# A hybrid decoder layer on eight cores: rows of tile 2 loaded ahead of the residual blocks, new engine orders, and an earlier opening of the weights' queue

## The diff under test

It touches four things. The list of loads in GpSimd's queue has another order. That queue is opened when row block 0 has landed instead of block 1. SyncE issues the rows of tile 2 (blocks 10 to 13) and the sample group's pooling state ahead of the residual blocks of tile 0. And the lists of all five engines are new throughout, with the same steps in another order and with other PSUM banks: attention of tile 0 begins with its first block of queries instead of the second, and parts of tile 2's projection stand ahead of tile 1's. Of the lists only the beginnings are shown.

```diff
-LOADS = [('w', 2), ('c', 0), ('w', 0), ('x', 9), ('x', 4), ('w', 3), ('w', 1), ('w', 4), ('x', 5), ('w', 6), ('w', 5),
-         ('wp', 0), ('x', 6), ('x', 7), ('w', 7), ('x', 8), ('w', 8), ('wo', 0), ('wo', 1), ('wo', 2), ('wo', 3),
+LOADS = [('c', 0), ('w', 0), ('x', 4), ('w', 3), ('w', 6), ('w', 4), ('x', 5), ('x', 6), ('w', 8), ('w', 1), ('x', 9),
+         ('x', 7), ('wp', 0), ('w', 5), ('x', 8), ('w', 2), ('w', 7), ('wo', 0), ('wo', 1), ('wo', 2), ('wo', 3),
          ('wo', 4), ('wo', 5), ('wo', 6), ('wo', 7)]
...
     "PE": """
-        warm.0.6 xt.0@0 warm.1.5 xt.1@1 warm.3.5 xt.2@2 warm.5.4 xt.3@3 z1.0.5@0 z.0.5 z1.0.0@1 z.0.0 z1.0.1@2
-        z.0.1 z1.0.4@3 nrm.0.0@0 z.0.4 z1.0.6@2 z.0.6 xt.4@0 nrm.0.6@3 z1.0.2@1 z.0.2 z1.h.2@0 z.h.2 z1.h.1@3
...
+        warm.0.6 xt.0@0 warm.1.5 xt.1@1 warm.3.5 xt.2@2 warm.5.4 xt.3@3 z1.0.0@0 z.0.0 z1.0.1@1 z.0.1 nrm.0.0@2
+        z1.0.7@3 z.0.7 xt.4@1 z1.0.6@2 z.0.6 nrm.0.7@0 z1.h.1@1 z.h.1 nrm.0.6@0 z1.0.9@1 z.0.9 z1.h.0@3 z.h.0
+        nrm.0.9@0 z1.0.8@2 z.0.8 xt.5@0 nrm.h.0@1 nrm.0.8@0 xt.6@1 z1.0.17@3 z.0.17 z1.0.2@0 z.0.2 sc.0.0
+        z1.0.3@1 z.0.3 xt.7@2 sc.0.1 ga1.0.0@0 ga.0.0 ga1.0.1@1 ga.0.1 ga1.0.2@2 ga.0.2 sc.0.2 pv.0.0 pv.0.1
...
     "ACT": """
-        xs.0 xs.1 xs.2 xs.3 z.0.5 xs.4 z.0.0 z.0.1 nrm.0.0 z.0.4 z.0.6 nrm.0.6 z.0.2 z.h.2 z.h.1 xs.5 z.0.8
-        z.0.3 z.0.7 nrm.0.8 nrm.0.7 z.h.0 nrm.h.0 z.0.9 xs.6 nrm.0.9 xs.7 ga.0.0 ga.0.1 z.0.14 ga.0.2 sc.0.2
-        xs.8 sc.0.3 z.0.15 z.0.17 z.0.16 xs.9 z.1.2 z.1.5 sc.0.4 xs.10 sc.0.5 z.1.9 z.1.15 z.1.16 xs.11 nrm.1.9
-        z.1.6 sc.0.6 nrm.1.6 sc.0.7 xs.12 sc.0.0 ga.0.3 z.1.1 xs.13 sc.0.1 xs.14 z.1.8 xs.15 nrm.1.8 z.1.7
...
+        xs.0 xs.1 xs.2 xs.3 xs.4 z.0.0 z.0.1 nrm.0.0 z.0.7 z.0.6 nrm.0.7 z.h.1 nrm.0.6 xs.5 z.0.9 xs.6 nrm.0.9
+        z.h.0 z.0.8 nrm.h.0 nrm.0.8 xs.7 z.0.2 sc.0.0 z.0.3 sc.0.1 xs.8 xs.9 z.0.17 ga.0.0 ga.0.1 ga.0.2 z.0.5
+        z.h.2 sc.0.2 z.0.4 sc.0.3 xs.10 sc.0.4 z.1.9 sc.0.5 xs.11 nrm.1.9 sc.0.6 ga.0.3 z.0.16 z.0.15 z.1.1
+        sc.0.7 z.1.16 z.1.17 z.0.14 xs.12 z.1.5 xs.13 z.1.14 z.1.4 xs.14 xs.15 z.2.8 nrm.2.8 z.2.0 nrm.2.0 z.2.7
...
     "SP": """
-        xr0 ld.10 sld ld.11 ld.12 ld.13 ld.14 out.0.1.1 ld.15 ld.16 ld.17 out.0.2.1 out.0.3.1 oldp old.0 old.1
...
+        ld.10 sld ld.11 ld.12 ld.13 xr0 ld.14 ld.15 ld.16 ld.17 out.0.0.1 out.0.1.1 out.0.2.1 out.0.3.1 oldp snk
...
-            pool.wait_ge(s_xb[1], 16)
+            pool.wait_ge(s_xb[0], 16)
```

More of the change, by code:

```diff
@@ L64 @@
     "PE": """
-        warm.0.6 xt.0@0 warm.1.5 xt.1@1 warm.3.5 xt.2@2 warm.5.4 xt.3@3 z1.0.5@0 z.0.5 z1.0.0@1 z.0.0 z1.0.1@2
-        z.0.1 z1.0.4@3 nrm.0.0@0 z.0.4 z1.0.6@2 z.0.6 xt.4@0 nrm.0.6@3 z1.0.2@1 z.0.2 z1.h.2@0 z.h.2 z1.h.1@3
-        z.h.1 z1.0.3@2 z1.0.8@1 z.0.8 z.0.3 z1.0.7@0 z.0.7 nrm.0.8@3 xt.5@2 nrm.0.7@2 z1.h.0@3 z.h.0 z1.0.9@1
-        nrm.h.0@2 z.0.9 ga1.0.0@2 nrm.0.9@0 ga.0.0 ga1.0.1@3 ga.0.1 ga1.0.2@0 ga.0.2 z1.0.14@1 z.0.14 sc.0.2
-        xt.6@2 z1.0.15@3 pp.0.0@1 xt.7@0 z.0.15 z1.0.17@2 z.0.17 sc.0.3 z1.0.16@1 z.0.16 sc.0.4 xt.8@0 pv.0.2
@@ L70 @@
[L70 to L94, removed]
@@ L95 @@
-        out1.3.1.0@0 out.3.1.0 out1.3.1.1@2 out.3.1.1 tr.3.3@3 out1.3.2.0@1 out.3.2.0 out1.3.2.1@0 out.3.2.1
-        out1.3.3.0@2 out.3.3.0 out1.3.3.1@3 out.3.3.1
+        warm.0.6 xt.0@0 warm.1.5 xt.1@1 warm.3.5 xt.2@2 warm.5.4 xt.3@3 z1.0.0@0 z.0.0 z1.0.1@1 z.0.1 nrm.0.0@2
+        z1.0.7@3 z.0.7 xt.4@1 z1.0.6@2 z.0.6 nrm.0.7@0 z1.h.1@1 z.h.1 nrm.0.6@0 z1.0.9@1 z.0.9 z1.h.0@3 z.h.0
+        nrm.0.9@0 z1.0.8@2 z.0.8 xt.5@0 nrm.h.0@1 nrm.0.8@0 xt.6@1 z1.0.17@3 z.0.17 z1.0.2@0 z.0.2 sc.0.0
+        z1.0.3@1 z.0.3 xt.7@2 sc.0.1 ga1.0.0@0 ga.0.0 ga1.0.1@1 ga.0.1 ga1.0.2@2 ga.0.2 sc.0.2 pv.0.0 pv.0.1
@@ new lines @@
+        z1.0.5@3 z.0.5 z1.h.2@0 z.h.2 ga1.0.3@1 ga.0.3 z1.0.4@2 z.0.4 sc.0.3 xt.8@3 tr.0.0@0 pv.0.2 xt.9@2
+        sc.0.4 z1.1.9@3 z.1.9 pv.0.3 z1.0.16@0 sc.0.5 nrm.1.9@2 z.0.16 sc.0.6 pv.0.4 pv.0.5 z1.0.15@2 z.0.15
+        sc.0.7 z1.1.1@3 tr.0.1@1 z.1.1 pp.0.3@0 pp.0.2@2 z1.0.14@1 z1.1.17@3 z1.1.16@0 tr.0.2@2 z.1.16 z.1.17
+        pv.0.6 pp.0.1@2 z.0.14 pv.0.7 xt.10@0 z1.1.5@2 xt.11@3 pp.0.0@1 z.1.5 z1.1.4@0 tr.0.3@3 z1.1.14@1 z.1.14
+        out1.0.0.0@2 out.0.0.0 xt.12@3 z.1.4 out1.0.0.1@1 out.0.0.1 xt.13@2 out1.0.1.0@3 out.0.1.0 z1.2.8@0
@@ new lines @@
+        z.2.8 out1.0.1.1@1 z1.2.0@2 nrm.2.8@3 z.2.0 out.0.1.1 z1.2.7@3 out1.0.2.0@0 out.0.2.0 nrm.2.0@1 z.2.7
+        out1.0.2.1@0 out.0.2.1 nrm.2.7@1 out1.0.3.0@2 out.0.3.0 z1.1.0@0 out1.0.3.1@1 out.0.3.1 z.1.0 z1.2.1@3
+        z1.1.6@2 nrm.1.0@1 z.1.6 z.2.1 z1.1.7@1 nrm.1.6@0 z.1.7 z1.1.2@3 z1.1.8@0 nrm.1.7@2 z.1.8 z.1.2 z1.s.0@2
+        nrm.1.8@1 z.s.0 pp.1.0@3 z1.1.15@1 sc.1.0 z1.2.14@0 nrm.s.0@3 z.2.14 sc.1.1 pp.1.2@3 z.1.15 z1.2.9@2
+        sc.1.2 pv.1.0 z.2.9 pv.1.1 z1.2.16@3 nrm.2.9@0 z.2.16 z1.1.3@1 z.1.3 sc.1.3 pv.1.2 pp.1.3@0 kt.0@1
@@ new lines @@
+        kt.1@2 sc.1.4 z1.2.17@0 z.2.17 hist.0@1 pv.1.3 hist.1@2 pp.1.1@3 snk@0 z1.2.5@1 z.2.5 sc.1.5 z1.2.2@3
+        z.2.2 sc.1.6 z1.2.4@2 z.2.4 z1.2.3@0 z.2.3 ssc.0@1 pp.2.0@3 snu@2 pp.s.0@0 pp.s.1@1 pp.s.2@3 pp.s.3@0
+        ssc.1@1 z1.2.15@3 z.2.15 ga1.1.0@0 pp.2.2@2 ga.1.0 ga1.1.1@1 spv@32 ga.1.1 ga1.1.2@0 tr.1.0@2 ga1.2.0@3
+        pp.2.3@1 ga.2.0 ga.1.2 pv.1.4 ga1.1.3@1 pv.1.5 out1.1.0.0@3 pp.2.1@2 tr.1.1@0 out.1.0.0 sc.1.7
+        out1.1.0.1@2 tr.1.2@0 out.1.0.1 pv.1.6 out1.1.1.0@3 out.1.1.0 pv.1.7 out1.1.1.1@0 out.1.1.1 ga1.2.1@2
@@ new lines @@
+        ga.2.1 ga1.2.2@3 ga.2.2 ga.1.3 out.s.0.1@0 xt.14@2 out1.1.2.0@3 xt.15@1 out.1.2.0 tr.1.3@0 ga1.2.3@2
+        ga.2.3 out1.1.2.1@1 out.1.2.1 xt.16@0 out1.1.3.0@3 out.1.3.0 xt.17@2 out1.1.3.1@1 out.1.3.1 z1.3.0@0
+        z.3.0 z1.3.14@3 z.3.14 nrm.3.0@2 z1.3.8@1 z.3.8 z1.3.2@3 z.3.2 z1.3.1@2 nrm.3.8@0 z.3.1 z1.2.6@3 z.2.6
+        pp.3.0@0 z1.3.5@2 nrm.2.6@1 z.3.5 z1.3.6@0 z.3.6 z1.3.15@1 sc.2.0 nrm.3.6@2 z1.3.9@3 z.3.9 sc.2.1 z.3.15
+        pv.2.0 nrm.3.9@2 z1.3.16@0 sc.2.2 z.3.16 pv.2.1 z1.3.7@2 sc.2.3 z.3.7 z1.3.4@3 pv.2.2 nrm.3.7@1 tr.2.0@0
@@ new lines @@
+        z.3.4 out1.2.0.0@0 out.2.0.0 sc.2.4 out1.2.0.1@1 out.2.0.1 sc.2.5 pv.2.3 ga1.3.0@3 ga.3.0 sc.2.6 pv.2.4
+        z1.3.3@2 pp.3.2@0 tr.2.1@1 z.3.3 pv.2.5 ga1.3.1@3 ga.3.1 fin_u@0 z1.3.17@1 sc.2.7 z.3.17 pv.2.6
+        out1.2.1.0@2 pp.3.3@0 tr.2.2@3 ga1.3.2@1 ga.3.2 sc.3.0 out.2.1.0 pv.2.7 out1.2.1.1@0 sc.3.1 pp.3.1@3
+        out.2.1.1 out1.2.2.0@2 out.2.2.0 tr.2.3@1 sc.3.2 pv.3.0 ga1.3.3@3 pv.3.1 ga.3.3 sc.3.3 out1.2.2.1@0
+        out.2.2.1 sc.3.4 pv.3.2 tr.3.0@1 pv.3.3 out1.2.3.0@2 out.2.3.0 out1.2.3.1@0 sc.3.5 out.2.3.1 pv.3.4
@@ L97 @@
+        tr.3.1@3 out1.3.0.0@1 sc.3.6 out.3.0.0 pv.3.5 out1.3.0.1@2 sc.3.7 out.3.0.1 out1.3.1.0@0 pv.3.6
+        out.3.1.0 tr.3.2@3 out1.3.1.1@1 pv.3.7 out.3.1.1 out1.3.2.0@2 out.3.2.0 out1.3.2.1@0 tr.3.3@3 out.3.2.1
+        out1.3.3.0@1 out.3.3.0 out1.3.3.1@2 out.3.3.1
     """,
     "ACT": """
-        xs.0 xs.1 xs.2 xs.3 z.0.5 xs.4 z.0.0 z.0.1 nrm.0.0 z.0.4 z.0.6 nrm.0.6 z.0.2 z.h.2 z.h.1 xs.5 z.0.8
-        z.0.3 z.0.7 nrm.0.8 nrm.0.7 z.h.0 nrm.h.0 z.0.9 xs.6 nrm.0.9 xs.7 ga.0.0 ga.0.1 z.0.14 ga.0.2 sc.0.2
@@ L101 @@
-        xs.8 sc.0.3 z.0.15 z.0.17 z.0.16 xs.9 z.1.2 z.1.5 sc.0.4 xs.10 sc.0.5 z.1.9 z.1.15 z.1.16 xs.11 nrm.1.9
-        z.1.6 sc.0.6 nrm.1.6 sc.0.7 xs.12 sc.0.0 ga.0.3 z.1.1 xs.13 sc.0.1 xs.14 z.1.8 xs.15 nrm.1.8 z.1.7
-        nrm.1.7 z.1.4 z.1.0 nrm.1.0 z.1.3 z.2.1 sc.1.0 sc.1.1 z.1.17 z.1.14 sc.1.2 sc.1.3 z.2.15 ga.1.1 ga.1.2
-        sc.1.4 z.2.3 sc.1.5 z.2.16 z.2.5 z.2.2 ga.1.3 ga.1.0 z.2.17 xs.16 xs.17 z.2.14 ga.2.0 z.2.4 sc.1.6
-        ga.2.1 sc.1.7 z.3.8 nrm.3.8 ga.2.2 z.s.0 sgs z.3.2 nrm.s.0 z.3.7 z.3.4 nrm.3.7 z.3.0 nrm.3.0 z.2.7 z.3.5
@@ L106 @@
-        nrm.2.7 z.2.6 nrm.2.6 z.2.0 nrm.2.0 z.3.6 nrm.3.6 z.3.9 nrm.3.9 z.2.9 ssc.0 nrm.2.9 ssc.1 ga.2.3 z.2.8
-        nrm.2.8 z.3.3 sc.2.0 sc.2.1 z.3.16 z.3.17 sc.2.2 z.3.14 sc.2.3 sc.2.4 z.3.15 ga.3.0 sc.2.5 sc.2.6 ga.3.1
-        sc.2.7 sc.3.0 z.3.1 sc.3.1 sc.3.2 sc.3.3 sc.3.4 ga.3.2 sc.3.5 ga.3.3 sc.3.6 sc.3.7
+        xs.0 xs.1 xs.2 xs.3 xs.4 z.0.0 z.0.1 nrm.0.0 z.0.7 z.0.6 nrm.0.7 z.h.1 nrm.0.6 xs.5 z.0.9 xs.6 nrm.0.9
+        z.h.0 z.0.8 nrm.h.0 nrm.0.8 xs.7 z.0.2 sc.0.0 z.0.3 sc.0.1 xs.8 xs.9 z.0.17 ga.0.0 ga.0.1 ga.0.2 z.0.5
@@ new lines @@
+        z.h.2 sc.0.2 z.0.4 sc.0.3 xs.10 sc.0.4 z.1.9 sc.0.5 xs.11 nrm.1.9 sc.0.6 ga.0.3 z.0.16 z.0.15 z.1.1
+        sc.0.7 z.1.16 z.1.17 z.0.14 xs.12 z.1.5 xs.13 z.1.14 z.1.4 xs.14 xs.15 z.2.8 nrm.2.8 z.2.0 nrm.2.0 z.2.7
+        nrm.2.7 z.1.0 nrm.1.0 z.1.6 z.2.1 nrm.1.6 z.1.7 nrm.1.7 z.1.8 z.1.2 nrm.1.8 z.s.0 sc.1.0 nrm.s.0 sc.1.1
+        sgs z.2.14 z.1.15 z.2.9 sc.1.2 nrm.2.9 z.1.3 sc.1.3 z.2.16 z.2.17 sc.1.4 z.2.5 sc.1.5 z.2.2 z.2.4 z.2.3
+        ssc.0 ssc.1 z.2.15 ga.1.0 ga.1.1 ga.2.0 ga.1.2 sc.1.6 sc.1.7 ga.2.1 ga.2.2 ga.1.3 xs.16 xs.17 ga.2.3
@@ L109 @@
+        z.3.0 z.3.14 nrm.3.0 z.3.8 z.3.2 nrm.3.8 z.3.1 z.2.6 nrm.2.6 z.3.5 z.3.6 sc.2.0 nrm.3.6 z.3.9 sc.2.1
+        nrm.3.9 sc.2.2 z.3.15 z.3.16 z.3.7 sc.2.3 nrm.3.7 z.3.4 sc.2.4 sc.2.5 ga.3.0 z.3.3 sc.2.6 ga.3.1 z.3.17
```

(32 more changed lines are left out.)

## The computation

```python
def layer(x):
    z = rms(x, norm_w) @ w_in          # 1024 -> 2304: q, k, v, gate_attn, u, gate_pool
    q, k = rms(q), rms(k)              # per head
    a = sliding_window_attention(q, k, v, sinks)      # window 128, blocks of 128 queries
    p = (trailing_mean(u, (2, 4, 8, 16)) - u) @ w_pool * pool_scale
    return x + concat(a * silu(gate_attn), p * silu(gate_pool)) @ w_out
...
# sample group: one new token for each sequence, with cached keys, values and u rows
# also returned: last 128 keys and values, last 15 rows of u, for prompt and sample group
```

## The kernel as it stood

| | |
|---|---|
| Time, median of 3 runs | 285.46 us (285.3 to 285.96) |
| The profiled execution: span of its slowest core | 285.2 us (cores 279.2 to 285.2) |
| TensorE busy | 255.4 us, 90% |
| ScalarE busy | 175.9 us, 62% |
| VectorE busy | 153.0 us, 54% |
| GpSimd busy | 84.9 us, 30% |
| Mean granted TensorE clock | 0.967 to 0.970 |
| ScalarE's first sum of squares (block 0) begins at | 6.2 us |

### Profiler output for the unedited kernel

How to read it: one execution, slowest core, us unless ns; L and a number is a source line. 1 busy time by engine, 2 the same in 40 slices (tenths; PEclk the granted TensorE clock), 3 DMA queues, 4 the chain that set the end, 5 groups by cost and what they waited for, 6 DMA issues and landing times.

```text
span 285.2 us, 5575 instructions; the slowest of 8 cores (279.2 to 285.2 us)
## 1 busy us (share of the span) xinstructions
PE 255.4 (90%) x1859; PEld 125.9 (44%) x1859; DVE 153.0 (54%) x268; ACT 175.9 (62%) x271; POOL 84.9 (30%) x92
## 2 busy tenths in 40 slices
PE   5867979999049999999999999989999999999995
PEld 1326543444024654544464474434434445445442
DVE  1651356675027869273158761433274885965752
ACT  3614677994079887588678667766346885328500
POOL 0593176314402011241176541000007731013110
PEclk9999999999859999999999999997799999999999
DMA  6799999999990429904000000012024344552133
GB/s 147 193 159 197 208 186 242 175 222 241 244 276 20 147 88 289 260 20 75 2 0 2 0 3 2 23 56 77 0 83 151 106 132 147 168 203 93 76 147 151
DMA packets 11374, 35.71 MB, mean 125 GB/s; under 512 B 2000, under 2 KB 2544, under 8 KB 11201
## 3 DMA queue, kind: packets, MB, share of 16 engines
q1 hardware_dynamic: 7119, 24.35, 26.2%
q0 software_dynamic: 4080, 10.88, 21.6%
q10 hardware_dynamic: 146, 0.11, 0.2%
HBM read 34.67 MB, written 11.21 MB: 161 GB/s over the span
## 4 chain that ended last, share of the span: by engine, by line
PE 65%; DMA 23%; POOL 4%; issue 3%; DVE 2%; ACT 2%; SPq 1%; DVEq 0%; ACTq 0%; POOLq 0%
PE B L494 21%; PE B L595 20%; DMA win<-w_in 13%; DMA xb<-xh 10%; PE B L508 7%; PE BS L542 3%; PE BO L562 3%; PE B L485 2%; PE B L518 2%; PE B L570 1%; POOL mixt L1015 1%; PE B L471 1%; PE B L449 1%; POOL win L964 1%; PE B L530 1%
## 5 line engine op out<-in xcount | busy, mean ns | idle before, releaser
L494 PE MATMUL B<-hT,win 128*128 128x512 bf16 x408 | 99.0, 383 | 3.4 <-DVE mixTs L852 1.6
L595 PE MATMUL B<-wout,mixT 128*128 128x512 bf16 x256 | 63.4, 388 | 0.0
L494 PEld LDWEIGHTS B<-hT,win 128*128 128x128 bf16 x408 | 38.0, 98 | 46.7 <-issue 9.0
L1015 POOL TENSOR_TENSOR mixt<-og,sga 128x512 bf16<-128x512 f32 x16 | 22.2, 1389 | 81.5 <-DVE og L876 58.9
L761 ACT ACTIVATE PT<-BS 128x1024 bf16<-128x1024 f32 x32 | 32.7, 1023 | 21.5 <-PE BO L562 12.9
L1000 POOL TENSOR_TENSOR pta<-uT 128x527 f32<-128x527 f32 x16 | 18.4, 1149 | 88.3 <-DVE dT L834 52.7
L595 PEld LDWEIGHTS B<-wout,mixT 128*128 128x128 bf16 x256 | 23.6, 100 | 27.1 <-issue 4.9
L861 DVE TENSOR_TENSOR PT<-PT,cstf 128x1024 bf16<-128x1024 bf16 x32 | 24.4, 761 | 16.2 <-ACT PT L761 15.9
L508 PE MATMUL B<-win,hT 128*128 128x512 bf16 x128 | 32.2, 389 | 0.8 <-DVE mixT L882 0.5
L790 DVE SCALAR_TENSOR_TENSOR hn<-xb,st,nwb_s 128x1024 bf16<-128x1024 f32 x16 | 21.9, 1367 | 18.4 <-ACT st L695 18.4
L542 PE MATMUL BS<-qTn,kTn 64*128 64x512 bf16 x64 | 12.7, 392 | 10.3 <-ACT PT L761 10.2
(11 more groups left out here) (139 smaller groups left out, 312.2 us busy)
## 6 DMA issues: line engine op xcount, KB each, us to landing
xb<-xh SPq DMA_DIRECT2D x12, 512.0 KB, 8.6
yb<-xh SPq DMA_DIRECT2D x12, 512.0 KB, 6.4
y<-yb SPq DMA_DIRECT2D x12, 512.0 KB, 3.0
win<-w_in POOLq DMA_DIRECT2D x9, 512.0 KB, 19.8
xb<-xh POOLq DMA_DIRECT2D x4, 512.0 KB, 29.8
wout<-w_out POOLq DMA_DIRECT2D x8, 256.0 KB, 43.1
y<-xb SPq DMA_DIRECT2D x3, 512.0 KB, 2.8
nks<-ck SPq DMA_DIRECT2D x3, 256.0 KB, 8.1
```

The lines of the kernel that those rows point to most:

```text
L494: ins = h.matmul(bank[:, 0:T], win[:, j, k, :], H[:, k, 0:T], start=(k == 0), stop=(k == 7))
L595: ins = h.matmul(bank[:], mixT[src % 2][:, m, b * 128:(b + 1) * 128], wout[:, m, nh * 512:(nh + 1) * 512], start=(m == 0), stop=(m == 7))
L1015: h.tensor_tensor(out=mixt[:], in0=og[:], in1=sga[:, b, :], op=ALU.mult).then_inc(s_mixa, 1)
```

## Timing with the edit

Change in run time: -1.6%.

The kernel after takes 280.61 us, the median of 4 runs (280.29 to 281.05). The kernel before, run beside it, took 285.38 us (284.44 to 285.96). The ratio is 0.9837, with a 95% interval of 0.9806 to 0.9868. That is 4.8 us faster; 277 us was forecast, in a range of 271.5 to 283.5.

The account below looks back on a forecast made before the run. Where the change acts, the kernel was taken to be bound first by its loads, then by TensorE. The sum was 285.5 - 5 (wait) - 1.5 (slow clock) - 2 (queue opening) = 277 us, range 271.5 to 283.5.

Parts of the forecast that it names:

- the first term of the prediction: SyncE's loads: block 10, issued first, lands near 62 to 64 us instead of 79; gain 5 us.
- The wait of 10.2 us: TensorE's score matmuls at 82.02, waiting for ScalarE's exponential: 5 us stays, as two shorter waits.
- The slow clock: Stretch from 60 to 90 us, mean grant 0.83: about 1.5 us gained back.
- The opening of the weights' queue: Start of the weights' loads, opened by the first block: 2 us gained, since the weights' end moves all that follows.
- The new lists: Later order, from 90 us on: as dense in TensorE already, counted as 0, give or take 3 us.

Follow-up runs that it names:

- the two small edits: Kernel before with rows of tile 2 ahead of the residual blocks and the weights' queue opened by row block 0: 278.12 us, ratio 0.973.

## Review

### Why the prediction was right, and which of its terms was mis-sized

**The main cause.** Before the change, ScalarE stood 11.48 us before a sum of squares because row block 10 of tile 2, issued behind 2 MB of residual blocks, came 21 us after its issue; the next exponential and then TensorE's score matmuls stood behind it, TensorE for 10.21 us. With the rows of tile 2 put first in SyncE's queue, block 10 came 8.1 us after its issue. That line of the change alone, on the kernel before, measured 281.17 us beside 286.06 us, a gain of 4.9 us and a ratio of 0.9838; the whole change has 0.9837. Taken out of the kernel after, it leaves 290.67 us. The main cause of the 4.8 us is this order of transfers. It was the first term of the prediction, and it holds.

The Trainium skill, in "DMA: Bandwidth & Descriptors", section "Issuing engines are not separate DMA queues", says that transfers started by different engines end on the same 16 DMA engines and interleave. The trace agrees: the pieces of w_out, issued by GpSimd from 19.5 us (19.1 after), landed 43.1 us (40.2) later by the median, so beside what SyncE issued, and the DMA engines were busy all the time (1.06 and 1.02 from 60 to 75 us, before and after). What could be chosen was what came first within a queue.

**The wait of 10.2 us was to shrink to 5 us.** The prediction said that about 5 us of it would stay, as two shorter waits for blocks 10 and 11. In the profiled core TensorE's waits there are 1.1 us behind block 10 and 3.1 us behind block 11, 4.2 us in all; over the eight cores they are 0.8 to 4.2 us, and the median of TensorE's idle time from 60 to 90 us went from 10.3 to 5.2 us. That step was right, and so was the reason: the new lists ask for block 11 too early. With its step moved five places down in ScalarE's list (and four in VectorE's) the kernel took 277.34 us, a ratio of 0.9696 against 0.9837, or 4.0 us.

**The slow clock was to give back 1.5 us.** This was mis-sized. It was counted as gone with the long wait, but the slow clock came back without it: the eight matmuls behind the wait of 3.1 us took 3.57 us, at a granted clock of 0.50, which is the level of 1.2 GHz, where eight of that shape had taken 1.90 us at 1.00, the level of 2.4 GHz. That is 1.7 us for one such group. From 60 to 90 us the mean clock rose only from 0.83 to 0.89, and between 30 and 45 us, where it was 1.00 on all eight cores before, it is 0.91 by their mean. Over the span it is 0.967 in the profiled core, 0.969 in the one profiled before; over all cores and runs it is 0.973 against 0.970. Next to nothing came back. With the rows of tile 2 put first and nothing else changed it is 0.981.

**The opening of the weights' queue was to give 2 us.** With everything else as before it did more: 283.16 us beside 286.06 us, 2.8 us. The median end of the weights over the cores moved by 2.0 us (53.3 to 51.3). In the new lists the same edit is worth about 1 us (282.55 us without it, ratio 0.9873 against 0.9837, with overlapping intervals), perhaps because the waits for later row blocks take up part of it; that was not tried by itself.

**The new lists were to count as 0.** This is the step that failed. The prediction looked at their late part, from 90 us on, and there it held: in the slowest core TensorE idles 8.4 us in the kernel after and 8.2 us before (6.4 and 8.3 us by the median of the cores). But the two small edits on the old lists, with the old order of loads, took 278.12 us, a ratio of 0.973, where the whole change has 0.9837. The new lists and the new order of loads together so cost 3.1 us, most of it ahead of 90 us: up to there TensorE idles 16.9 us in the profiled core of the kernel after and 14.2 us in that of the kernel with the two edits, behind it 8.4 and 7.9 us. Between 60 and 90 us the two are even (5.2 and 5.1 us idle by the median of the cores): the new lists have the waits behind blocks 10 and 11, the old ones a wait of 4.8 us for a residual block. What differs is the first 60 us, with 10.2 us idle against 7.9, and the clock from 30 to 45 us, 0.91 by the mean of the cores against 1.00 on every core. So two things are known of the cost: it shows in the first 60 us, and asking for block 11 later makes up for it (a ratio of 0.9696 beside the 0.973 of the kernel with the two edits, with overlapping intervals). Which steps of the lists or of the loads make the early idle time stays open.

The forecast of 277 us is within 1.2 us of the kernel with the two small edits alone (278.12 us), and that is partly luck. The row order alone gave 4.9 us where 6.5 had been counted (5 and 1.5 of the clock), the opening alone 2.8 us where 2 had been counted, and the two errors partly offset each other. The missing term of the sum, near 3 us, is most of the 3.6 us between 277 and 280.61 us. The order of loads was not separated from the lists, as most of the lists are written for it.

**Why so much hangs on one step of ScalarE.** The Trainium skill, in "PSUM — Partial Sum Buffer", section "Engine vs sequencer instructions", says that the queues of ScalarE, VectorE and GpSimd are strictly first in, first out. The trace agrees: with the input of the key norm at hand since 64.2 us, ScalarE stood 3.82 us before block 11, until 68.64 us, and the norm, the next step in its list, was computed at 70.69 us; with that step ahead of block 11 it was computed at 65.19 us.

### What to carry to other kernels

When an engine that works in a written order stands before a load, read what was issued ahead of that load in the same queue, and put first what is needed first: here one line was worth 4.9 us. Then look for the wait that the displaced transfers bring, and for a transfer in the queue that itself waits for an engine: with the rows first on the old lists, SyncE stood 10.8 us before one of them, with all others behind it. Place each consumer of a load behind the work whose inputs are already there: moving one step five places (and its partner on VectorE four) gave another 4.0 us. A set of edits made together should be measured one by one, as a good one can carry one that costs; here two edits of one line each were 3.1 us better than the full change with its rewritten lists and its new order of loads.

### What was not expected

The slow clock needs no long wait ahead of it. In the profiled core of the kernel after, the windows around its fall are:

```profile
65.00:67.00 2.00, 0.81 (x11) 0.41 (x10) 1.91 (x3) 0.00 (x0) 1.86 (x2) 1.00 0.98 302
67.00:69.00 2.00, 0.41 (x8) 0.31 (x8) 0.85 (x1) 0.36 (x1) 1.71 (x3) 1.00 1.05 320
69.00:71.00 2.00, 0.00 (x0) 0.00 (x0) 0.14 (x1) 1.54 (x5) 2.00 (x2) 0.53 1.01 302
```

The first number behind the length is TensorE's busy time, the third from the end the granted clock. The clock fell to 0.50 near 69.1 us, less than a microsecond after the wait of 3.1 us had begun (68.4), behind four microseconds in which TensorE had worked 1.2. The group of eight 128x512 matmuls behind it took 3.57 us instead of 1.90. With block 11 asked for later, in a core whose longest wait in this part was 1.7 us, the clock fell near 68.5 us all the same, and such a group took 3.11 us. Behind a wait of 4.79 us for a residual block, in the kernel with the rows first alone, eight took 3.57 us as well.

The end of the weights differs much between the cores, and the earlier opening narrows it. Before, the first transfer behind the weights was issued between 50.9 and 55.8 us; with the rows first alone between 50.8 and 54.2; in the kernel after with the late opening between 50.5 and 55.2. With the early opening it was between 50.9 and 53.0 us on the old lists, between 50.4 and 52.2 with both small edits, and between 50.5 and 52.2 in the kernel after. The metric is the slowest core, so this may be why the opening alone gave 2.8 us where the median end moved by 2.0 us: the latest end moved by 2.9 us, from 55.83 to 52.95. No run shows what narrows the spread.
